# Full transposes in the joined inverses, and 64-column products split by output halves

### Which function is being tuned?

```python
def wkv7_scan(r, w, k, v, a, bb):
    def step(state, inp):
        r_t, w_t, k_t, v_t, a_t, b_t = inp
        sa = jnp.einsum("bhvk,bhk->bhv", state, a_t)
        state = state * w_t[:, :, None, :] + sa[..., None] * b_t[:, :, None, :] + v_t[..., None] * k_t[:, :, None, :]
        return state, jnp.einsum("bhvk,bhk->bhv", state, r_t)
    _, ys = lax.scan(step, state0, xs)
    return jnp.moveaxis(ys, 0, 1)
```

```python
    A = jnp.where(strict, bc[..., :, None] * kk * decay, 0.0) + jnp.eye(C, dtype=jnp.float32)
    u = lax.linalg.triangular_solve(A, bc[..., None] * vc, left_side=True, lower=True, unit_diagonal=True)
    w = lax.linalg.triangular_solve(A, bc[..., None] * jnp.exp(G)[..., None] * kc,
                                    left_side=True, lower=True, unit_diagonal=True)
```

### What was edited?

1. A pair's blocks are kept as one tile of 512 columns with the two tiles' blocks of a head beside each other. Their turn is made by four transposes of 128x128, each of which turns a 64x64 block of both tiles and both sides, in place of 16 products of 64x64 with the identity.
2. The mask, the copy of the turn and the addition of a pair are one instruction of 512 columns each, over two adjacent PSUM banks, in place of two of 256.
3. In the first mixer, the products with 64 output columns in the right sides, the solves and the outputs are each split into two with 64 columns of the stationary operand (`for b in sides`).
4. An older function that is not called, `invert`, goes.

The products of the first mixer:

```diff
@@ right_side
                         for j in range(4):
-                            last = pe.matmul(bank.ap[:, j * N:(j + 1) * N], w["mv"][:, j, 256:384], v[:, t, head(g, j)],
-                                             start=True, stop=(t == 0))
+                            for b in sides:
+                                last = pe.matmul(bank.ap[b, col(j)], w["mv"][:, j, 256:384][:, b], v[:, t, head(g, j)],
+                                                 start=True, stop=(t == 0))
                             if t:
-                                last = pe.matmul(bank.ap[:, j * N:(j + 1) * N], tv_of[t][half[g], j, 256:384], old(g, j),
-                                                 start=False, stop=True)
+                                for b in sides:
+                                    last = pe.matmul(bank.ap[b, col(j)], tv_of[t][half[g], j, 256:384][:, b], old(g, j),
+                                                     start=False, stop=True)
@@ solve
                         for j in range(4):
-                            last = pe.matmul(bank.ap[:, j * N:(j + 1) * N], w["XT"][:, j * P:(j + 1) * P],
-                                             w["rhs"][:, j * N:(j + 1) * N], start=True, stop=True)
+                            for b in sides:
+                                last = pe.matmul(bank.ap[b, col(j)], r4(w["XT"])[:, j, b], w["rhs"][:, col(j)], start=True, stop=True)
@@ outputs
                             c = head(g, j)
-                            o = bank.ap[:, j * N:(j + 1) * N]
-                            pe.matmul(o, w["mv"][:, j, P:256], w["rhs"][:, j * N:(j + 1) * N], start=True, stop=False)
-                            last = pe.matmul(o, w["mv"][:, j, 384:512], v[:, t, c], start=False, stop=(t == 0))
+                            for b in sides:
+                                pe.matmul(bank.ap[b, col(j)], w["mv"][:, j, P:256][:, b], w["rhs"][:, col(j)], start=True, stop=False)
+                            for b in sides:
+                                last = pe.matmul(bank.ap[b, col(j)], w["mv"][:, j, 384:512][:, b], v[:, t, c],
+                                                 start=False, stop=(t == 0))
                             if t:
-                                last = pe.matmul(o, tv_of[t][half[g], j, 384:512], old(g, j), start=False, stop=True)
+                                for b in sides:
+                                    last = pe.matmul(bank.ap[b, col(j)], tv_of[t][half[g], j, 384:512][:, b], old(g, j),
+                                                     start=False, stop=True)
```

More of the change, by code:

```diff
@@ L1122, in paired_attention @@
             return V.at()
[L1124 to L1273, removed]
-                    last.then_inc(*M.tick())
-                have = M.at()
-                @block.vector
-                def _(dve):
-                    dve.wait_ge(*have)
-                    dve.tensor_copy(r4(g["XT"])[upper, :, lower], r4(bank.ap[upper, 0:256])).then_inc(*V.tick())
-                bank.free = V.at()
-                g["have"] = [V.at(), g["turned"], g.get("cleared")]
@@ L1288, in build, with start_blocks @@
         col = lambda j: slice(j * 64, (j + 1) * 64)
-        def start_blocks(g):
+        def take_two():
+            if turn[0] % 2:
+                turn[0] += 1
+            at = turn[0] % BANKS
+            both_banks = psum[:, at * BANK:(at + 2) * BANK].rearrange("p (s n) -> p s n", s=2)[:, :, 0:256]
+            return [take_bank(), take_bank()], both_banks.rearrange("p s (j n) -> p s j n", j=4)
+        def start_blocks(pair, t):
+            g = pair["groups"][t]
+            first = pair["blocks_t"][:, t, :]
             @block.vector
@@ L1296, in _, with invert_pairs @@
                 for b in sides:
-                    dve.tensor_tensor(r4(g["blocks_t"])[b], g["NT"][b, :, b],
+                    dve.tensor_tensor(r4(first)[b], g["NT"][b, :, b],
                                       const("pair64")[b].unsqueeze(1).to_broadcast([64, 4, 64]), ALU.mult).then_inc(*V.tick())
                 dve.wait_ge(*V.at())
-                dve.tensor_tensor(r4(g["blocks_t"]), r4(g["blocks_t"]), wide(const("ident64")), ALU.add).then_inc(*V.tick())
-            g["turned"] = V.at()
-        def invert_pairs(of, after, during={}):
-            across = lambda g, b: b if not g["across"] else (lower if b is upper else upper)
-            pairs = [p["groups"] for p in of]
-            for n_pair, pair in enumerate(pairs):
-                two = [take_bank() for _ in pair]
+                dve.tensor_tensor(r4(first), r4(first), wide(const("ident64")), ALU.add).then_inc(*V.tick())
+            g["started"] = V.at()
+        def invert_pairs(pairs, after, during={}):
+            for pair in pairs:
+                pair["by_tile"] = pair["blocks"].rearrange("p (j t n) -> p t j n", t=TT, n=64)
+                two, together = take_two()
                 @block.tensor
                 def _(pe):
-                    for due in unseen(pe, [b.free for b in two], [g["turned"] for g in pair]):
+                    for due in unseen(pe, [b.free for b in two], [g["started"] for g in pair["groups"]]):
                         pe.wait_ge(*due)
-                    for g, bank in zip(pair, two):
+                    for t in range(TT):
                         for j in range(4):
                             for b in sides:
-                                last = pe.matmul(bank.ap[b, col(j)], g["blocks_t"][b, col(j)], ident[b, b], start=True, stop=True)
+                                last = pe.matmul(two[t].ap[b, col(j)], pair["blocks_t"][b, t, col(j)], ident[b, b], start=True, stop=True)
                     last.then_inc(*M.tick())
@@ L1325, in _ @@
                     act.wait_ge(*turned)
-                    for g, bank in zip(pair, two):
-                        act.copy(g["blocks"], bank.ap[:, 0:256]).then_inc(*S.tick())
-                for g, bank in zip(pair, two):
-                    bank.free = g["have"] = S.at()
+                    act.copy(pair["by_tile"], together).then_inc(*S.tick())
+                two[0].free = two[1].free = pair["have"] = S.at()
             for n, s in enumerate(LEVELS):
-                for n_pair, pair in enumerate(pairs):
-                    two = [take_bank() for _ in pair]
+                for pair in pairs:
+                    two, together = take_two()
+                    bank = take_bank()
                     @block.tensor
                     def _(pe):
-                        for due in unseen(pe, [b.free for b in two], [g["have"] for g in pair]):
+                        for due in unseen(pe, [b.free for b in two], pair["have"]):
                             pe.wait_ge(*due)
                         for j in range(4):
-                            for g, bank in zip(pair, two):
-                                for b in sides:
-                                    last = pe.matmul(bank.ap[across(g, b), col(j)], g["NT"][b, j, b], g["blocks"][b, col(j)],
+                            for t, g in enumerate(pair["groups"]):
+                                for b, of_side in zip(sides, two):
+                                    last = pe.matmul(of_side.ap[sides[t], col(j)], g["NT"][b, j, b], pair["by_tile"][b, t, j, :],
                                                      start=True, stop=True)
                         last.then_inc(*M.tick())
-                    have = M.at()
+                        for due in unseen(pe, bank.free):
+                            pe.wait_ge(*due)
+                        for j in range(4):
+                            last = pe.transpose(bank.ap[:, j * P:(j + 1) * P], pair["blocks"][:, j * P:(j + 1) * P], ident)
+                        last.then_inc(*M.tick())
+                    turned = M.at()
+                    have = turned[0], turned[1] - 1
                     @block.vector
@@ L1350, in _ @@
                         dve.wait_ge(*have)
-                        for g, bank in zip(pair, two):
-                            dve.tensor_tensor(r4(g["low"]), r4(bank.ap[:, 0:256]), wide(const(f"level{s}")), ALU.mult).then_inc(*V.tick())
-                    for g, bank in zip(pair, two):
-                        bank.free = g["low_have"] = V.at()
-                    two = [take_bank() for _ in pair]
-                    @block.tensor
-                    def _(pe):
-                        for due in unseen(pe, [b.free for b in two]):
-                            pe.wait_ge(*due)
-                        for j in range(4):
-                            for g, bank in zip(pair, two):
-                                for b in sides:
-                                    last = pe.matmul(bank.ap[across(g, b), col(j)], g["blocks"][b, col(j)], ident[b, b],
-                                                     start=True, stop=True)
-                        last.then_inc(*M.tick())
-                    turned = M.at()
```

(81 more changed lines are left out.)

### What did one profiled run look like?

How to read it: one execution, slowest core, us unless ns; L and a number is a source line. 1 busy time by engine, 2 the same in 40 slices (tenths; PEclk the granted TensorE clock), 3 DMA queues, 4 the chain that set the end, 5 groups by cost and what they waited for, 6 DMA issues and landing times. The chain is left out here.

```text
span 2663.6 us, 40356 instructions
## 1 busy us (share of the span) xinstructions
PE 2478.5 (93%) x15332; PEld 2084.5 (78%) x15332; DVE 1805.8 (68%) x2484; ACT 1426.0 (54%) x1924; POOL 323.0 (12%) x215
## 2 busy tenths in 40 slices
PE   7878989998998999989998997799999999999998
PEld 6457658988886699866997986688888888888887
DVE  3665445557665555573455764788898888998897
ACT  4242234445553444243444642578777777778776
POOL 4110200004542000000002531000000000000000
PEclk9888799999999999988998999899999999999999
DMA  6510125543322255522554400899999999999995
GB/s 252 172 56 10 69 72 177 189 171 134 137 92 99 99 171 180 182 87 95 190 182 163 147 33 1 325 369 386 381 369 377 391 366 387 378 377 376 380 381 217
DMA packets 180012, 573.88 MB, mean 215 GB/s; under 512 B 11966, under 2 KB 81726, under 8 KB 136764
## 3 DMA queue, kind: packets, MB, share of 16 engines
q1 hardware_dynamic: 175932, 558.27, 56.3%
q0 software_dynamic: 2992, 11.01, 1.6%
q10 hardware_dynamic: 976, 3.03, 0.3%
HBM read 564.16 MB, written 6.29 MB: 214 GB/s over the span
## 5 line engine op out<-in xcount | busy, mean ns | idle before, releaser
L3637 DVE TENSOR_TENSOR moe_weights_low<-ring,moe_weights_high 128x1024 fp32r<-128x1024 f32 x672 | 779.8, 1218 | 95.5 <-ACT moe_weights_high L3886 95.4
L3886 ACT CAST moe_weights_high<-ring 128x1024 fp32r<-128x1024 f32 x672 | 687.0, 1053 | 108.9 <-PE banks L258 106.1
L256 PE MATMUL banks<-moe_weights_high,moe_rows_high 128*128 128x512 f32 x896 | 354.6, 396 | 3.1 <-DVE moe_rows_low L3642 2.5
L258 PE MATMUL banks<-moe_weights_low,moe_rows_high 128*128 128x512 f32 x896 | 350.2, 391 | 0.0
L257 PE MATMUL banks<-moe_weights_high,moe_rows_low 128*128 128x512 f32 x896 | 349.5, 390 | 0.0
L256 PE MATMUL banks<-ffn_x_high,ffn_weights_high 128*128 128x256 f32 x1056 | 299.1, 283 | 0.7 <-DVE ffn_x_low L3260 0.7
L257 PE MATMUL banks<-ffn_x_high,ring_low 128*128 128x256 f32 x1056 | 297.5, 282 | 0.0
L258 PE MATMUL banks<-ffn_x_low,ffn_weights_high 128*128 128x256 f32 x1056 | 297.4, 282 | 0.0
L3436 DVE TENSOR_TENSOR ring_low<-ring,ffn_weights_high 128x2048 fp32r<-128x2048 f32 x60 | 134.8, 2288 | 128.6 <-ACT ffn_weights_high L3410 128.6
L256 PEld LDWEIGHTS banks<-ffn_x_high,ffn_weights_high 128*128 128x128 f32 x1056 | 199.1, 189 | 4.2 <-DVE ffn_x_low L3260 1.4
L257 PEld LDWEIGHTS banks<-ffn_x_high,ring_low 128*128 128x128 f32 x1056 | 199.5, 189 | 2.7
(11 more groups left out here) (630 smaller groups left out, 4744.4 us busy)
## 6 DMA issues: line engine op xcount, KB each, us to landing
ring<-in_moe_gate_pieces SPq DMA_DIRECT2D x112, 1024.0 KB, 7.0
ring<-in_moe_up_pieces SPq DMA_DIRECT2D x112, 1024.0 KB, 7.2
ring<-in_moe_down_pieces SPq DMA_DIRECT2D x112, 1024.0 KB, 7.2
ring<-in_ffn_w SPq DMA_DIRECT2D x66, 1024.0 KB, 7.8
ring<-in_od_w_in SPq DMA_DIRECT2D x10, 2048.0 KB, 8.0
ring<-in_o_w_in SPq DMA_DIRECT2D x8, 2048.0 KB, 9.2
ring<-in_e_ffn_w_gate SPq DMA_DIRECT2D x11, 1024.0 KB, 5.4
ring<-in_e_ffn_w_up SPq DMA_DIRECT2D x11, 1024.0 KB, 8.0
```

Source lines behind the costliest of these rows:

```text
L256: pe.matmul(out_, lh, rh, start=start, stop=False)
L258: return pe.matmul(out_, lh, rl, start=False, stop=stop)
L3637: dve.tensor_tensor(lo[:, b], piece, hi[:, b].bitcast(F32), ALU.subtract).then_inc(sems["lo_done"], 1)
L3886: act.copy(hi[:, b * 1024:(b + 1) * 1024], piece).then_inc(sems["hi_done"], 1)
```

### How fast was the old version?

| | |
|---|---|
| median of 3 runs | 2663.72 us (2663.7 to 2672.25) |
| profiled execution | 2665.42 us |
| its span | 2663.6 us |
| mean granted clock of TensorE in the span | 0.948 |
| TensorE (PE) busy | 2478.5 us, 93% |
| TensorE's weight loads (PEld) busy | 2084.5 us, 78% |
| VectorE (DVE) busy | 1805.8 us, 68% |
| ScalarE (ACT) busy | 1426.0 us, 54% |

### What was expected?

The prediction took TensorE as the engine the others wait for in both changed places. Savings of 15 (recurrence) + 1 (first solve) + 2 (inverses' issue) + 1 (single evictions) = 19 us, shaded to 18, gave 2646 us, range 2634 to 2660.

### Faster or slower?

Run time went down by 1.3%.

| | before | after |
|---|---|---|
| median | 2665.41 us (4 runs, 2663.7 to 2672.25) | 2626.62 us (4 runs, 2625.93 to 2632.72) |
| ratio to before | | 0.9866, 95% interval 0.9848 to 0.9885 |
| profiled execution, its span | 2665.42, 2663.6 us | 2627.18, 2625.3 us |
| mean granted clock in the span | 0.948 | 0.958 |
| first inverse, its five levels | 24.83 us | 20.18 us |

By the ratio on record the kernel is 1.34% faster, where 0.67% was forecast (2646 against 2663.72 us); the medians of the table differ by 38.8 us. The page of the kernel after shows the totals; TensorE's busy time fell by 29.8 us.

The account below looks back on a forecast made before the run.

Parts of the forecast that it names:

- halving the 33.39 us and taking 15 us: First mixer's recurrence: split products in different array halves work side by side, 33.39 us becoming 16.7; 15 us taken as saved.
- 1 us per inverse from "issue": Both inverses: 28 of 96 records per pair and level go, saving 1 us of idle time in each.
- single evictions: Inverses: single evictions in place of two, claimed to save 1 us.
- The risk named for the other side: Halves run one after another, sparser inverses lose clock: 18 us more, about 2682 us; slower given 0.05.
- The first right side: First mixer: splitting its products saves nothing, since TensorE waits behind it for VectorE, busy 2.00 of 3.81 us.
- The first solve: First mixer: splitting the products of this 2.25 us stretch saves 1 us.

### Why was the prediction wrong?

The forecast was 2646 us (2634 to 2660); the kernel took 2626.62. The places and the direction were right, and two terms of the sum were too small. **The main cause of the outcome is TensorE's granted clock: the first mixer's recurrence, from the outputs of its first tile to those of its second, ran at 0.50 before and at 1.00 after, and together with the shorter products this took it from 33.39 to 12.55 us. That is 20.8 of the 38.3 us by which the profiled executions differ.** Of the change's two parts the split of the products brought it, and not the new inverses: with the old inverses and the split products the recurrence took 12.55 us at 1.00 too, and with the new inverses and whole products 28.57 us, most of it at 0.50.

**The step that failed: halving the 33.39 us and taking 15 us.** The forecast halved the turns that the array needs and left the clock where the trace of before had it. Halving holds roughly where all products cover 128 rows, at equal clock: the first tile's outputs at 1.00 took 3.62 us with whole products, 3.02 us with split products one half after the other, and 1.91 us side by side. But at 0.50 they had taken 6.88 us. Where products over 128 and 64 rows alternate it doesn't hold: 0.36 us per whole product at 1.00 became 0.26 us. So the 12.55 us are the shorter products and the doubled clock together.

No run had the old order at 1.00 throughout, or the split at 0.50. An estimate from the rates at both levels (6.88 and 3.62 us for the outputs, 0.61 and 0.36 us per alternating product) puts the 33.39 us at 18 to 20 us with the clock at 1.00. By it the clock is worth 14 to 16 of the 20.8 us and the shorter products the rest, and at an unchanged clock the forecast's 15 us would have been too much, some 10 to 12 us. The term came out short only because the clock, which the forecast left at 0.50 in this term, rose. With the new inverses and whole products that were only put in another order, the recurrence took 15.41 us at 1.00, and the kernel was 1.06% faster than before (ratio 0.9894, 0.9874 to 0.9914), against 1.34% for the change.

**What set the clock in the recurrence.** Four kernels had the same new inverses and entered the outputs at 1.00. With products over 128 and 64 rows alternating, it fell to 0.50 in the right side of tile 1 when the products were whole (28.57 us) and when they were split but one half was done after the other (31.73 us). It stayed at 1.00 when the halves were side by side (12.55 us), still alternating, and when whole products were grouped by rows (15.41 us). In all four TensorE counts as busy for the whole stretch, so the busy share did not tell. Nor did the time that the changes of rows cost: 0.14 us per product (0.36 in place of 0.22 us whole, 0.26 in place of 0.12 us side by side, all at 1.00), and with the halves side by side the clock stayed. What the runs show is that alternation lost the clock unless neighbours overlapped; what in it does so is not shown. The Trainium skill ("TensorEngine Tiling (Array Packing)", Tiling Modes, Key Properties) states that a change of tiling mode drains TensorE, and that different tiles load and multiply in parallel; these traces agree with both, with 0.36 against 0.22 us and 1.91 against 3.02 us. The Trainium skill ("TensorE: Matmul & The Clock Gate", Part 1) states that the gate follows how busy the engine has been; here the profile's busy time was 100% on either side of the fall.

**The step mis-sized: 1 us per inverse from "issue".** That is idle time of TensorE in which it waited for nothing that the profile shows. The forecast took it in proportion to the records, 28 of 96. It went altogether. The levels of the two inverses took 24.83 and 25.52 us and then 20.18 and 20.42 us, 9.8 us less in place of the 3 us forecast (2 for this, 1 for single evictions). With the turns made by products of 64x64 again, and all else of the change kept, they took 27.20 and 28.30 us, with 6.4 us named "issue" in the first; with the masks, copies and additions as two instructions again, and the transposes kept, they took 21.39 and 20.56 us. So the transposes made the gain, and not by their own time: TensorE is busy for 19.2 us in the first inverse's levels before and after. That their number of records does it, as the forecast had it, fits but was not separated from their shape. The instruction queue moved 7 packets, 0.11 MB, over the first inverse's levels before, and 5 packets, 0.08 MB, after. The Trainium skill ("Runtime: NRT & Kernel Launch", Instruction fetch mechanics) calls the cost of crossing a block boundary of the instruction stream mostly hidden; if these idle stretches are fetches, they were not hidden here. No run separates fetching from other causes of "issue".

**What was not counted.** Work that the change leaves alone was faster with the clock: the new state (the products that carry the recurrence from the first tile to the second) went from 3.24 to 1.51 us, and the large product behind the recurrence from 16.88 to 14.00 us. The risk named for the other side, a lost clock in sparser inverses, did not come: their clock rose from 0.93 to 1.00.

**What was right.** The first right side gave nothing, as VectorE was waited for behind it. The first solve gave 1.06 us of the 1 us forecast, though part of it by the clock, which rose from 0.84 to 1.00 there.

**What stays open.** In the kernel before the clock had fallen in the first solve, ahead of any alternation, and it stayed at 0.50 for 15 us of other products; with the old inverses and the split products it fell at nearly the same place and was back within about 4 us. No run shows why. Nor is it shown why the old inverses took 4.7 us longer in sum with the split products, or where 2.3 us went behind the second inverse; there the kernels of this study scatter between 1052.3 and 1056.2 us from the second inverse's first solve to the end. And each kernel's clock is known from one trace: with the split products one half after the other, five executions took 2639 to 2654 us, the traced one took longest, and the shortest had a mean granted clock of 0.959 where the others had 0.951 to 0.954, so the clock may not have fallen alike in all of them.

### What carries over to other kernels?

Look at the granted clock of a stretch before pricing a change there: at 0.50, a term taken from the trace holds up to twice the time that the work needs (6.88 against 3.62 us here), and a change that gives back the clock gives back that part too, and some of it in the work around. A stretch that is busy throughout can still be losing its clock: here whole products over 128 and 64 rows alternated, and grouping them by rows, an edit of two loops, took the recurrence from 28.57 to 15.41 us, where the whole split reached 12.55. In chains of many small products look at the idle time named "issue": here it vanished when 280 of an inverse's 960 records went.

### What did the runs show of the hardware that was not expected?

- A float32 record of 64 streamed columns takes less than half the time when its stationary tile is half as wide, and less again side by side; the forecast had expected half. At 1.00 it was 0.11 us for 128x128 (3.62 us for 32 records), 0.05 us for 128x64 with one half after the other (3.02 us for 64), and 0.03 us with the halves side by side (1.91 us for 64).
- The clock fell to 0.50 within stretches that the profile shows as busy without a break: with the new inverses and whole products it was 0.50 from about 256.5 us to about 283.7 us, and came back only in the large product behind the recurrence.
- Putting split products in another order, with the same records, took 31.73 us in place of 12.55 us.
- A change between products over 128 and over 64 rows cost 0.14 us at 1.00, with whole products and with halves side by side; the clock fell with the first and not with the second.
